# Norm, turn and split of x moved from a stage of its own into the projection's first pass, which becomes the one over v

**Profiler page.** How to read it: one execution, slowest core, us unless ns; L and a number is a source line. 1 busy time by engine, 2 the same in 40 slices (tenths; PEclk the granted TensorE clock), 3 DMA queues, 4 the chain that set the end, 5 groups by cost and what they waited for, 6 DMA issues and landing times. The chain is left out here.

```text
span 2917.3 us, 39880 instructions
## 1 busy us (share of the span) xinstructions
PE 2521.2 (86%) x13479; PEld 2153.0 (74%) x13480; DVE 1266.7 (43%) x1733; ACT 1016.2 (35%) x1671; POOL 376.2 (13%) x463
## 2 busy tenths in 40 slices
PE   3499999996999999995999995037999999898996
PEld 3499999995888888884788884025777777676775
DVE  5244420012433352213444452446666665557562
ACT  5211111122332242322222221045556565556562
POOL 1100000000121121100000000221211221112120
PEclk6699999997999999997999997569999999999998
DMA  8777766665746565545444443348867886768682
GB/s 305 271 271 259 255 229 210 231 253 204 273 168 210 159 221 169 197 155 177 163 147 147 154 143 118 125 155 292 292 216 263 282 274 221 266 223 312 223 276 68
DMA packets 234972, 625.58 MB, mean 214 GB/s; under 512 B 34342, under 2 KB 77550, under 8 KB 218566
## 3 DMA queue, kind: packets, MB, share of 16 engines
q1 hardware_dynamic: 194278, 487.23, 47.7%
q0 software_dynamic: 34832, 131.22, 14.1%
q10 hardware_dynamic: 5776, 5.98, 0.6%
HBM read 505.41 MB, written 155.00 MB: 226 GB/s over the span
## 5 line engine op out<-in xcount | busy, mean ns | idle before, releaser
L526 PE MATMUL proj_acc<-proj_w_hi,proj_xs 128*128 128x384 f32 (+1 forms) x2176 | 441.3, 323 | 37.2 <-DMA proj_xs<-xT 37.2
L2066 DVE TENSOR_TENSOR moe_gu_lo<-raw_gu,moe_gu_hi 128x1024 fp32r<-128x1024 f32 x256 | 305.6, 1221 | 224.2 <-ACT moe_gu_hi L1987 222.8
L526 PEld LDWEIGHTS proj_acc<-proj_w_hi,proj_xs 128*128 128x128 f32 x2176 | 366.2, 189 | 37.6 <-issue 37.6
L849 PE MATMUL attn_gate_ps<-attn_w_hi,attn_xs 128*128 128x512 f32 x1088 | 372.6, 414 | 8.6 <-DVE attn_w_lo L966 8.0
L1918 PE MATMUL moe_gu<-moe_gu_hi,moe_xT_m 128*128 128x512 f32 x1024 | 347.5, 412 | 28.5 <-DVEq L2100 18.9
L1987 ACT ACTIVATE moe_gu_hi<-raw_gu 128x1024 fp32r<-128x1024 f32 x256 | 263.9, 1054 | 167.1 <-DMA raw_gu<-w_up 77.2
L526 PE MATMUL proj_acc<-proj_w_lo,proj_xs 128*128 128x384 f32 (+1 forms) x1088 | 262.5, 322 | 0.0
L1918 PEld LDWEIGHTS moe_gu<-moe_gu_hi,moe_xT_m 128*128 128x128 f32 x1024 | 200.3, 196 | 82.6 <-DVE moe_d_lo L2066 24.9
L849 PEld LDWEIGHTS attn_gate_ps<-attn_w_hi,attn_xs 128*128 128x128 f32 x1088 | 206.4, 194 | 51.7 <-issue 9.7
L849 PE MATMUL attn_gate_ps<-attn_w_lo,attn_xs 128*128 128x512 f32 x544 | 224.9, 413 | 0.0
L1918 PE MATMUL moe_gu<-moe_gu_lo,moe_xT_m 128*128 128x512 f32 x512 | 208.1, 406 | 0.0
(11 more groups left out here) (264 smaller groups left out, 3866.6 us busy)
## 6 DMA issues: line engine op xcount, KB each, us to landing
proj_xs<-xT SPq DMA_DIRECT2D x68, 1024.0 KB, 5.7
raw_gu<-w_gate SPq DMA_DIRECT2D x64, 1024.0 KB, 5.3
raw_gu<-w_up SPq DMA_DIRECT2D x64, 1024.0 KB, 8.4
raw_d<-w_down SPq DMA_DIRECT2D x64, 1024.0 KB, 13.1
attn_xs<-xT SPq DMA_DIRECT2D x34, 1024.0 KB, 5.1
xT<-norm_split POOLq DMA_DIRECT2D x17, 1024.0 KB, 5.0
proj_w_raw<-w_in POOLq DMA_DIRECT2D x24, 384.0 KB, 7.2
norm_xin<-x SPq DMA_DIRECT2D x17, 512.0 KB, 5.5
```

Of the source, the lines that this page charges most:

```text
L526: last = pe.matmul(acc[:, q, b, 0:nb], xs[:, q, xp, c, :], w[:, c, b * nb:(b + 1) * nb], start=(c == 0 and i == 0), stop=(c == KC - 1 and ...
L849: last = pe.matmul(ps_gate[:, half, :], xs[:, tile % 2, part, c, :], w[:, half, c, :], start=(i % PER == 0), stop=(i % PER == PER - 1))
L2066: dve.tensor_tensor(lo, raw, hi.bitcast(F32), ALU.subtract).then_inc(w_lo, 1)
```

**Old kernel.**

- timed runs, median: 2923.65 us
- profiled execution: 2918.84 us, span 2917.3 us
- PE busy: 2521.2 us, 86%
- DVE, ACT, POOL busy: 43%, 35%, 13%
- norm stage, last store issued: 85.31 us
- first product of the projection: 119.05 us
- first tile of q done: 129.72 us

**Computes.**

```python
z = rmsnorm(x, ln1) @ w_in
q, k, v, u, ga, gb = jnp.split(z, ...)
q = rmsnorm(q.reshape(B, T, N_HEADS, HEAD_DIM), q_gain)
k = rmsnorm(k.reshape(B, T, N_HEADS, HEAD_DIM), k_gain)
```

**Modification.** The norm stage is gone as a stage. `project` now gets x, and its passes are in the order v, q, k, u. In the first pass (v) `xs` isn't loaded: x is loaded two tiles ahead, normed by ACT and DVE, turned by PE between the fourth and the fifth chunk of the products of the tile before it, and split by ACT and DVE into `xs`, where PE uses it one tile later. SP stores `xs` to `xT` when its low part is done, and the q pass reads `xT` back after a wait for all 17 stores. The turned tile has one buffer in PSUM (two banks), as the accumulators, band and map products have the rest. In tile 0 PE waits for w chunk by chunk rather than for all eight. The tile of w in SBUF is 768 columns wide instead of 1024, and the last two tiles before the odd one are written out in all passes of PE and ACT and in the loads of SP, and in DVE's first pass. The indices of waits follow the new order: `normed` counts q and k, `copied_out` v and u.

```diff
-def norm_and_turn(nc, x, ln1, ident_in, xT):
...
-    groups = [("q", 0, 384), ("k", AW, 384), ("v", 2 * AW, 384), ("u", 3 * AW, 256)]
+    groups = [("v", 2 * AW, 384), ("q", 0, 384), ("k", AW, 384), ("u", 3 * AW, 256)]
...
-        w_raw = m.sb("w_raw", [P, KC, D])
-        w_hi = [m.sb(f"w_hi{i}", [P, KC, D], F32R) for i in range(2)]
-        w_lo = [m.sb(f"w_lo{i}", [P, KC, D], F32R) for i in range(2)]
+        w_raw = m.sb("w_raw", [P, KC, AW])
+        w_hi = [m.sb(f"w_hi{i}", [P, KC, AW], F32R) for i in range(2)]
+        w_lo = [m.sb(f"w_lo{i}", [P, KC, AW], F32R) for i in range(2)]
...
+        ps_turned = m.ps("turned", [P, 2, 512])
...
-            if g < 2:
-                wait(eng, normed, t + (g * TILES + 1))
+            if groups[g][0] in "qk":
+                wait(eng, normed, t + ("qk".index(groups[g][0]) * TILES + 1))
             else:
-                wait(eng, copied_out, t + ((g - 2) * TILES + 1))
+                wait(eng, copied_out, t + ("vu".index(groups[g][0]) * TILES + 1))
+
+
+
+        def first_half(s):
+            return (TILES + 1 - s) // 2
 
         @block.sync
         def _(sp):
+            def load_x(t, s):
+                sp.dma_start(xin[:, s, :], x[rows(t), :]).then_inc(x_in[s], 16)
+
+            load_x(0, 0)
+            sp.dma_start(ident[:, :], ident_in).then_inc(turn_in, 16)
+            sp.dma_start(lnrow[:, :], ln1[None, :].partition_broadcast(P)).then_inc(turn_in, 16)
+            load_x(1, 1)
...
-                    wait(sp, products, t + (g * TILES - 1))
-                    sp.dma_start(xs[:, q, :, :, :].bitcast(F32), xT[t]).then_inc(x_loaded[q], 16)
+                    if g == 0:
+                        sp.wait_ge(x_lo, t + 1)
+                        sp.dma_start(xT[t], xs[:, q, :, :, :].bitcast(F32)).then_inc(x_stored[q], 16)
+                        if not (isinstance(t, int) and t + 2 >= TILES):
+                            sp.wait_ge(x_normed, t + 1)
+                            load_x(t + 2, s)
+                    else:
+                        if g == 1 and isinstance(t, int) and t == 0:
+                            for i in range(2):
+                                sp.wait_ge(x_stored[i], 16 * first_half(i))
+                        wait(sp, products, t + (g * TILES - 1))
+                        sp.dma_start(xs[:, q, :, :, :].bitcast(F32), xT[t]).then_inc(x_loaded[q], 16)
...
+            def x_root(t, s, k):
+
+                act.wait_ge(x_in[s], 16 * k + 16)
+                act.activation(junk[:, :], xin[:, s, :], ACT.Square, accum_out=x_ss[:, s:s + 1]).then_inc(x_squared, 1)
+                act.wait_ge(x_squared, t + 1)
+                act.activation(x_rms[:, s:s + 1], x_ss[:, s:s + 1], ACT.Sqrt, bias=eps[:, 0:1], scale=1.0 / D).then_inc(x_rooted, 1)
+
+            def split_x(t, s, k):
+
+                act.wait_ge(x_turned, t + 1)
+                wait(act, products, t - 1)
+                wait(act, x_stored[s], 16 * k)
+                act.activation(xs[:, s, 0].rearrange("p (b c) n -> p b (c n)", b=2), ps_turned[:, :, :], ACT.Copy).then_inc(x_hi, 1)
+
             act.wait_ge(eps_set, 1)
+            x_root(0, 0, 0)
             for c in range(KC):
+                if c == KC // 2:
+                    split_x(0, 0, 0)
+                    x_root(1, 1, 0)
                 act.wait_ge(w_first[c], 16)
                 split_w(0, c)
             for g, (name, _, nb) in enumerate(groups):
                 def tile(t, s, k, g=g, name=name, nb=nb):
                     n = g * TILES + t
                     q, before = seat(g, s, k)
+                    if g == 0 and is_tile(t + 1):
+                        split_x(t + 1, 1 - s, k + s)
+                    if g == 0 and is_tile(t + 2):
+                        x_root(t + 2, s, k + 1)
...
+            def norm_x(t, s):
+                dve.wait_ge(x_rooted, t + 1)
+                dve.reciprocal(x_rstd[:, s:s + 1], x_rms[:, s:s + 1]).then_inc(x_inverted, 1)
+                dve.wait_ge(x_inverted, t + 1)
+                wait(dve, x_turned, t - 1)
+                dve.scalar_tensor_tensor(xn[:, s, :], xin[:, s, :], x_rstd[:, s:s + 1], lnrow[:, :], ALU.mult, ALU.mult).then_inc(x_normed, 1)
+
+            def split_x(t, s):
+                dve.wait_ge(x_hi, t + 1)
+                dve.tensor_tensor(xs[:, s, 1].rearrange("p (b c) n -> p b (c n)", b=2), ps_turned[:, :, :],
+                                  xs[:, s, 0].bitcast(F32).rearrange("p (b c) n -> p b (c n)", b=2), ALU.subtract).then_inc(x_lo, 1)
+
+            dve.wait_ge(turn_in, 32)
+            norm_x(0, 0)
+            for c in range(KC):
+                if c == KC // 2:
+                    split_x(0, 0)
+                    norm_x(1, 1)
+                split_w(0, c)
             dve.wait_ge(consts_in, 32)
-            for c in range(KC):
-                split_w(0, c)
             for g, (name, _, nb) in enumerate(groups):
-                def tile(t, s, k, g=g, nb=nb):
-                    n = g * TILES + t
+                def first(t, s, k):
+                    if is_tile(t + 1):
+                        split_x(t + 1, 1 - s)
+                    if is_tile(t + 2):
+                        norm_x(t + 2, s)
+                    if s == 1:
+                        split_w(1, k)
...
+            def turn_x(t, s):
+                pe.wait_ge(x_normed, t + 1)
+                wait(pe, x_lo, t)
+                for c in range(KC):
+                    last = pe.transpose(ps_turned[:, c // 4, (c % 4) * P:(c % 4 + 1) * P], xn[:, s, c * P:(c + 1) * P], ident[:, :])
+                last.then_inc(x_turned, 1)
+
+            pe.wait_ge(turn_in, 32)
+            turn_x(0, 0)
             for g, (name, _, nb) in enumerate(groups):
                 hi, lo = w_hi[g % 2], w_lo[g % 2]
-                pe.wait_ge(w_lo_done, KC * (g + 1))
+                if g:
+                    pe.wait_ge(w_lo_done, KC * (g + 1))
 
                 def tile(t, s, k, g=g, nb=nb, hi=hi, lo=lo):
                     n = g * TILES + t
                     q, before = seat(g, s, k)
-                    pe.wait_ge(x_loaded[q], 16 * before + 16)
-
+                    if g == 0:
+                        pe.wait_ge(x_lo, t + 1)
+                    else:
+                        pe.wait_ge(x_loaded[q], 16 * (before - first_half(q)) + 16)
                     if not (isinstance(t, int) and t < 2):
                         wait_output(pe, g, t - 2)
                     elif g:
                         wait_output(pe, g - 1, TILES + t - 2)
                     for c in range(KC):
+                        if g == 0 and isinstance(t, int) and t == 0:
+                            pe.wait_ge(w_lo_done, c + 1)
+                        if g == 0 and c == KC // 2 and is_tile(t + 1):
+                            turn_x(t + 1, 1 - s)
...
-                by_twos(pe, TILES, tile)
+                by_twos(pe, TILES, tile, peeled_last=1)
...
-    norm_and_turn(nc, a["x"], a["ln1"], a["ident"], xT)
```

More of the change, by code:

```diff
@@ L266, in project @@
         consts_in = m.sem("consts_in")
+        turn_in = m.sem("turn_in")
+        x_in = [m.sem(f"x_in{s}") for s in range(2)]
+        x_squared = m.sem("x_squared")
+        x_rooted = m.sem("x_rooted")
+        x_inverted = m.sem("x_inverted")
+        x_normed = m.sem("x_normed")
+        x_turned = m.sem("x_turned")
+        x_hi = m.sem("x_hi")
+        x_lo = m.sem("x_lo")
+        x_stored = [m.sem(f"x_stored{s}") for s in range(2)]
         pool_in = m.sem("pool_in")
@@ L346, in load @@
                             sp.dma_start(dst[bass.ds(k, 1), s], src[bass.ds(k, 1), s]).then_inc(copied, 16)
-                by_twos(sp, TILES, load)
+                by_twos(sp, TILES, load, peeled_last=1)
             for t in (TILES - 2, TILES - 1):
@@ L429, in tile @@
                         split_w(g + 1, k)
-                by_twos(act, TILES, tile)
+                by_twos(act, TILES, tile, peeled_last=1)
             act.wait_ge(banded, TILES)
@@ L449, in pool_results, with tile @@
                 dve.tensor_tensor(pT[:, 1], mapped_out[:, :, :], pT[:, 0].bitcast(F32), ALU.subtract).then_inc(p_lo, 1)
+            def norm_x(t, s):
[15 more added lines that the diff above has]
+                split_w(0, c)
             dve.wait_ge(consts_in, 32)
-            for c in range(KC):
-                split_w(0, c)
             for g, (name, _, nb) in enumerate(groups):
-                def tile(t, s, k, g=g, nb=nb):
-                    n = g * TILES + t
+                def first(t, s, k):
[5 more added lines that the diff above has]
+                        split_w(1, k)
+                def tile(t, s, k, g=g, nb=nb, qk="qk".find(name)):
+                    n = qk * TILES + t
                     q, before = seat(g, s, k)
@@ L469, in tile @@
                     dve.wait_ge(scaled, n + 1)
-                    dve.tensor_tensor(out[:, q, 0:AW], out[:, q, 0:AW], gain[:, g, :], ALU.mult).then_inc(normed, 1)
```

(8 more changed lines are left out.)

112 lines of the change are left out of this document (13 added, 99 removed).

**Estimate beforehand.** The prediction took PE as the bound nearly everywhere, but DMA up to 119.05 us. Its terms, 101.0 - 16.0 - 0 - 1.3 - 14.3 = 69.4 us gained, off the median 2923.65, gave 2854 us, range 2841 to 2876.

**Effect.** Run time went down by 2.6%.

The changed kernel took 2848.5 us in the median of four runs (2835.1 to 2851.8), against 2922.5 us of the kernel before in the same series. The ratio is 0.9736, with a 95% interval of 0.9702 to 0.977. The profiled execution took 2851.75 us (span 2850.2), 67.1 us less than the one of before.

A forecast was written before the change was run, and what follows sets the result against it.

The forecast's parts named there:

- Term 2: Turns in PE's stream of the first pass: sixteen turns of 8 transposes at 1.0 us each, 16.0 us lost.
- Term 4: Change from v to q pass: PE waits 1.3 us (bounds 0 and 4) for xT stored and read back.
- Term 3: Chain inside a first-pass tile: turn, split, x load and store stay hidden; cost 0, upper bound 5 us for late tiles.
- Term 1: Start of the kernel: without the norm stage PE's first product comes at 18.0 us, not 119.05; 101.0 us gained.
- (b): Rival, first pass: the x loop sets the pace, 6.4 us more on 16 tiles, kernel ends at 2956 us; 3%.
- Term 5: Change from k to u pass: PE idles 12.0 us for bands and xs, then 2.3 us at lower clock; 14.3 us lost.
- (a): Rival, first pass: it runs at DMA's pace, tiles of 11 us, 27 us more, 2881 us; 12%.
- (c): Rival, ahead of the u pass: no idle there since the bands are hidden after all, 2840 us; 7%.
- (d): Rival, turns in the first pass: each costs 2.2 us, 19 us more in all, 2873 us; 6%.
- (e): Rival, later stages: they run at the lower clock for longer and eat the gain, within 6 us of 2923; 2%.

**Why the prediction was right, and where not.**

The forecast was 2854 us and the measured median 2848.5. In the profiled executions it was 69.4 us to gain, and 67.1 came. By the medians of the series it was 74.0. The sum is close in part because terms missed in opposite directions: terms 2 and 4 cost 3.2 us less than forecast, which hides about half of the 6.7 that term 3 cost and had put at nothing; and a median that moves by some us with the stages behind the projection proves no single term. By its steps:

- **Term 1, the start: 18.0 forecast, 17.65 measured, and in part by luck.** The order of the steps was as worked out: norm from 11.43, turn from 12.86, high part from 15.33, low part from 16.37. What they waited for was not. x tile 0 was in at 5.2, some 1.5 us before its time in the working, and ACT's root was done at 9.3 and not at 11.0. But DVE also needed the row of norm weights (`lnrow`), which took 8.7 us to land (3.6 in the kernel before, where it was issued first), and ACT, on its first four chunks of w, waited 2.8 us in all for them:

```profile
11.23 0.16 DVE L404 RECIPROCAL proj_x_rstd<-proj_x_rms 128x1 f32<-128x1 f32 x1 [11.12 <-DMA proj_lnrow<-ln]
...
14.58 0.84 ACT L319 ACTIVATE proj_w_hi<-proj_w_raw 128x768 fp32r<-128x768 f32 x1 [0.73 <-DMA proj_w_raw<-w_in]
```

  So two loads set the start where the working had ACT's and DVE's own work. DVE's norm ended at 12.7 and ACT's fourth chunk at 15.4, where the working had 12.5 and 14.4 to 15; that the loads came so close to it is luck. That the low clock in tile 0 repeats was right: up to about 22 us pairs of products start 0.64 us apart, as they do behind the third turn at a granted clock of 0.50, and then 0.35. The row of the granted clock itself reads 1.00 in that stretch, so here only the spacing shows it.
- **Term 2, the turns: 16.0 forecast, 14.1 measured.** The mechanism held; the size was off by 0.09, as eight and the change over cost 0.88 and not 0.97, and by rounding up to 1.0. Turning twice gave 0.88 for the second eight as well. The trace has 0.27 us as the duration of one transpose, while the next starts 0.11 us later; what PE loses is the latter. By "TensorE: Matmul & The Clock Gate", "PE-mode transpose", of the Trainium skill one takes about 275 ns in a kernel's context (128x128 in bf16; here it is fp32); the trace agrees with that as a duration and not as a cost in the stream.
- **Term 3: 0 forecast, 4.3 us of wait and 2.4 at the lower clock measured. This is the step that failed.** The steady state was right: with the turn late, the chain came out at 3.5 us and PE waited 1.4 us where 1.6 were expected, and in the changed kernel no turn behind the third waits. (What the term calls x_lo of t+1 is the semaphore's count, so the low part of tile t.) What it missed is the one tile before the steady state. The working took x loads as landing in 5 to 6 us, from a median row of the norm stage, where nothing else was in SP's queue. At the start of the projection stage the trace of before had the other number: this row of SP's timeline, 7.16 us in one issue right behind the five constants, and PE's 37.2 us ended with that load.

```profile
96.16 7.16 SPq L339 DMA_DIRECT2D proj_xs<-xT  x1
```

  I took both for the backlog of w, and used them for the start and, as 25 us, for rival (b). In the changed kernel the constants of u in the same queue are what makes the wait: without them it is gone. They aren't the whole of the missed landing time, since the load took 11.0 us without them; and no run took them out of the kernel before. The upper bound of 5 us given for single late tiles didn't count the fall of the clock behind such a wait.
- **Term 4, v to q: 1.3 forecast, 0 measured.** The size of one landing was off: SP's two loads stand in the timeline of the changed kernel as

```profile
172.39 0.34 SPq L258 DMA_DIRECT2D xT<-proj_xs  x1
...
176.34 0.34 SPq L267 DMA_DIRECT2D proj_xs<-xT  x1
```

  so the last store was in within 3.9 us and not 5.0. The load took 5.7 and was in at 182.0, the tile ended at 182.4. It is hidden by 0.4 us, so narrowly that it was luck as well: with the late turns the same load took 9.0 us and PE waited 4.41.
- **Term 5, k to u: 12.0 of idle and 2.3 of clock forecast, 12.15 and 2.7 measured.** SP's timeline of the changed kernel has the bands at 470.01 and xs at 470.39, 4.5 us behind the end of k at 465.5 as in the earlier trace rows, and xs landed 7.0 us after its issue. The order alone makes it, in either kernel. The slower pair of the earlier trace rows was the better guide. By the fit in "DMA: Bandwidth & Descriptors", "Anatomy of one DMA", of the Trainium skill, which is given there for one DMA issued by GpSimd, the estimate of the idle was 10.8 us; no run with both loads behind the wait shows one under 12.08.

Of the rivals, (a) and (b), a first pass at DMA's pace or in the x loop, didn't come: the DMA shares in the pass are 0.77 to 0.86 and the period is 9.20. But (b) has its grain of truth in the third turn: x tile 2 took 11.7 us, just under the 12.2 from which that loop would decide. (c), no idle ahead of u, needed an edit, and is what the bands' own place gives. (d) fell with the doubled turn. (e) didn't come: 1.6 of the 67.1 us are from later stages.

**What to carry to other kernels.**

When a stage is folded into a loop, ask of every pass that changes its neighbour which wait had become trivial by the order: here a buffer shared between the gains and the bands cost 14 us the moment the pass between them was moved, and giving it a dead buffer gave them back. Constants that only a later pass needs don't belong in the queue that carries the first tiles: here moving all five ended a wait of 4.3 us, moving only the one in 4-byte pieces did nothing for it, and moving two of them left about half of it in one trace. A landing time from a quiet stretch isn't a bound for the start. And an idle of PE can cost more than its length: waits of 4.3 and 12.15 us had 2.4 and 2.7 us at the lower clock behind them, waits of 1.4 us none.

**What the runs showed that I had not expected.**

A long issue in SP's row was here a sign and not the cause. With the 4-byte constant moved away the store behind it was issued in 0.37 us instead of 5.27, and the x tile still came at the same time, because it then waited in the queue (16.4 us to landing instead of 11.7). And PE at the lower clock for a wait of 4.3 us: the stretches of the changed kernel around it (PE busy, PEld, DVE, ACT, POOL, clock, DMA share, GB/s) show the fall in the idle and the rise only some us after products run again.

```profile
32.00:36.00 4.00, 1.43 (x9) 1.11 (x7) 0.00 (x0) 1.27 (x3) 0.00 (x0) 1.00 1.02 422
36.00:40.00 4.00, 2.25 (x10) 2.26 (x11) 1.45 (x2) 1.12 (x3) 0.00 (x0) 0.50 0.89 373
40.00:44.00 4.00, 4.00 (x18) 4.00 (x17) 2.67 (x3) 2.10 (x4) 0.00 (x0) 0.65 0.24 98
```

Waits of 1.4 us in every tile, as with the late turn, left the clock at 1.00. And the unchanged stages behind the projection took from 2216 to 2239 us in fourteen traces, which is more than most single edits of this study are worth; only the point inside the trace told them apart.
